# Setup of a decoder step: the block-compression weights, page loads and first gate weights arranged anew

### What does this kernel compute?

```python
def rmsnorm(x, g):
    xf = x.astype(jnp.float32)
    y = xf * lax.rsqrt(jnp.mean(xf * xf, axis=-1, keepdims=True) + EPS)
    return (y * g.astype(jnp.float32)).astype(x.dtype)

def swiglu(x, w_in, w_out):
    gate, up = jnp.split(x @ w_in, 2, axis=-1)
    return (jax.nn.silu(gate) * up) @ w_out

def compress_blocks(kv_blocks, cmp_pe, w_cmp):
    out = jnp.einsum('bnlhcd,lcde->bnhce', kv_blocks, w_cmp, preferred_element_type=jnp.float32)
    return out + jnp.einsum('lcd,lcde->ce', cmp_pe, w_cmp, preferred_element_type=jnp.float32)

# x: 512 prompt rows and 64 sample rows of 1024
x = x + 0.5 * rmsnorm(swiglu(rmsnorm(x, ffn1_pre), ffn1_w_in, ffn1_w_out), ffn1_post)
past_cmp = cache_cmp[page_table].reshape(b, npb, BLK, N_KV_HEADS, 2, ATT_HEAD_DIM)   # 64 pages of 256 KB
ckv = compress_blocks(past_cmp, cmp_pe, w_cmp)   # w_cmp: 64 x 2 x 64 x 64
```

### What was edited?

- The compression weights are loaded once: keys' weights to partitions 0 to 63 by one queue, values' weights to 64 to 127 by the other, and ScalarE copies each to the other half in eight copies.
- On ScalarE's queue the three table stores to DRAM stand ahead of the page loads of groups 0 to 3; the loads of groups 4 to 7 follow every second square.
- GpSimd adds the squares in place of VectorE.
- The load of the first gate and up weights follows the page loads at once. The gate part is rounded, and its remainder formed, at the end of setup, in the place of the operand T2; GpSimd writes T2 after the gate products.
- In the first feed-forward TensorE does all gate products of chunk 0 before the up products.
- The joining of the values' halves (`cross` for c = 1) moves behind the block's end, and the copy of the turned values (`keep_values`) behind three more remainders.

The second feed-forward keeps its order. The diff, cut to its core:

```diff
@@ -210,9 +210,22 @@
                 self.ck = rows[:, 2 * self.ncol:2 * self.ncol + 2 * N_KV * ALL_PAGES].rearrange("p (c h n) -> p c h n", c=2, h=N_KV)
-                self.s_t, self.s_k, self.s_added, self.s_vc, self.s_ck = (sem("cp_" + n) for n in ("t", "k", "added", "vc", "ck"))
+                self.s_t, self.s_k, self.s_added, self.s_vc, self.s_ck, self.s_cross = (sem("cp_" + n) for n in ("t", "k", "added", "vc", "ck", "cross"))
+                self.mm = [sem(f"cp_mm{c}") for c in range(2)]
+
+            def cross(self, dve, c, lots):
+                dve.wait_ge(self.mm[c], lots)
+                for half in range(2):
+                    r, other = slice(64 * half, 64 * half + 64), slice(64 - 64 * half, P - 64 * half)
+                    dve.tensor_copy(self.crossed[r, c, :], PS[other, 2 + 2 * c + half, 0:self.ncol]).then_inc(self.s_cross, 1)
+                dve.wait_ge(self.s_cross, 4 * c + 2)
+                for half in range(2):
+                    r = slice(64 * half, 64 * half + 64)
+                    dve.tensor_tensor(self.crossed[r, c, :], self.crossed[r, c, :], PS[r, 2 + 2 * c + half, 0:self.ncol], ALU.add).then_inc(self.s_cross, 1)
             def add(self, dve):
+                self.cross(dve, 1, 2)
+                dve.wait_ge(self.s_cross, 8)
                 for c in range(2):
@@ -254,17 +267,20 @@
             wd = at(32896, 2 * HD, HD)
-            s_pe, s_w, s_cross, s_out_of, s_pe_set = (sem("cp_" + n) for n in ("pe", "w", "cross", "set_out", "pe_set"))
+            s_pe, s_out_of, s_pe_set, s_wc = (sem("cp_" + n) for n in ("pe", "set_out", "pe_set", "w_copied"))
+            s_w = [sem(f"cp_w{c}") for c in range(2)]
             ld_p = [sem(f"cp_pages{k}") for k in range(4)]
-            mm = [sem(f"cp_mm{c}") for c in range(2)]
+            mm = pages.mm
             s_page = sem("cp_page")
...
-            def load_weights(eng, half):
-                for j in range(8):
-                    eng.dma_start(wd[64 * half:64 * half + 64, :, :].rearrange("p (c d) e -> p c d e", c=2)[:, :, 8 * j:8 * j + 8, :],
-                                  kh.rearrange("l (c d) e -> l c d e", c=2)[:, :, 8 * j:8 * j + 8, :]).then_inc(s_w, 16)
+            def weights(half, c, q):
+                return wd[64 * half:64 * half + 64, c * HD + 16 * q:c * HD + 16 * q + 16, :]
+
+            def load_weights(eng, c):
+                for q in range(4):
+                    eng.dma_start(weights(c, c, q), kh[:, c * HD + 16 * q:c * HD + 16 * q + 16, :]).then_inc(s_w[c], 16)
@@ -306,8 +322,7 @@
                         load_pages(sp, u, 0)
-                    sp.wait_ge(mm[1], 1)
-                    ahead(sp)
+                    ex.load(sp, 0)
@@ -321,19 +336,13 @@
                                           io["cmp_pe"].rearrange("a l c d -> (a l) (c d)")).then_inc(s_pe, 16)
-                    act.wait_ge(s_page, 16)
-                    for u in range(4):
-                        load_pages(act, u, 4)
                     act.wait_ge(s_fr, 10)
...
                     act.dma_start(scr_n.ap()[:, :], fr[32:32 + N_HEADS, 0:LEN_R]).then_inc(s_scr, 16)
-                    act.wait_ge(s_xt, 10)
-                    act.wait_ge(s_scr, 48)
-                    for k in range(KD):
-                        if 2 <= k < 6:
-                            load_pages(act, k + 2, 4)
-                        nrm.square(act, k)
+                    act.wait_ge(s_page, 16)
+                    for u in range(4):
+                        load_pages(act, u, 4)
                     with nc.allow_non_contiguous_dma(reason="small vectors spread over partitions"):
@@ -341,15 +350,31 @@
                                           bass.AP(io["d_skip"].tensor, half, [[0, 64], [2, 8]])).then_inc(s_small, 16)
-                    act.wait_ge(s_out_of, 16)
+                    for c in range(2):
+                        act.wait_ge(s_w[c], 64)
+                        for q in range(4):
+                            act.copy(weights(1 - c, c, q), weights(c, c, q)).then_inc(s_wc, 1)
+                    act.wait_ge(s_xt, 10)
+                    act.wait_ge(s_scr, 48)
                     for k in range(KD):
-                        act.activation(x.rows_h(k), cut(xT[:, k, :]), ACT.Copy, scale=gain(k)).then_inc(s_xh, 1)
+                        nrm.square(act, k)
+                        if k % 2:
+                            load_pages(act, 4 + k // 2, 4)
                     act.wait_ge(s_small, 64)
...
                     nrm.take_root(act)
+                    act.wait_ge(s_out_of, 16)
+                    for k in range(KD):
+                        act.activation(x.rows_h(k), cut(xT[:, k, :]), ACT.Copy, scale=gain(k)).then_inc(s_xh, 1)
+                    ex.round_first(act, 0)
+
+                @block.gpsimd
+                def _(pool):
+                    for k in range(1, KD):
+                        nrm.add(pool, k)
@@ -391,7 +416,9 @@
-                    pe.wait_ge(s_w, 256)
+                    for c in range(2):
+                        pe.wait_ge(s_w[c], 64)
+                    pe.wait_ge(s_wc, 8)
                     pe.wait_ge(s_fr, 10)
@@ -462,10 +489,6 @@
                             pages_set_out(u, c)
-                        if u < 3:
-                            nrm.add(dve, u + 1)
-                    for k in range(4, KD):
-                        nrm.add(dve, k)
                     for c in range(2):
@@ -476,15 +499,8 @@
                         dve.scalar_tensor_tensor(x.rows_l(k), cut(xT[:, k, :]), gain(k), x.rows_h_f32(k), ALU.mult, ALU.subtract).then_inc(s_xl, 1)
-                    for c in range(2):
-                        dve.wait_ge(mm[c], LOTS)
-                        for half in range(2):
-                            r, other = slice(64 * half, 64 * half + 64), slice(64 - 64 * half, P - 64 * half)
-                            dve.tensor_copy(pages.crossed[r, c, :], PS[other, 2 + 2 * c + half, 0:NCOL]).then_inc(s_cross, 1)
-                        dve.wait_ge(s_cross, 4 * c + 2)
-                        for half in range(2):
-                            r = slice(64 * half, 64 * half + 64)
-                            dve.tensor_tensor(pages.crossed[r, c, :], pages.crossed[r, c, :], PS[r, 2 + 2 * c + half, 0:NCOL], ALU.add).then_inc(s_cross, 1)
+                    ex.rest_of_first(dve, 0)
+                    pages.cross(dve, 0, LOTS)
@@ -612,6 +628,7 @@
         A_FIRST = 13824
+        A_T2 = 4 * 2304
         assert A_Y == 35328 and A_RAW + 4096 <= AW
@@ -648,7 +665,9 @@
-            def __init__(self, tag, w_in):
+            def __init__(self, tag, w_in, first_at):
+                self.w0 = [Split(f"{tag}_w0g", first_at, KD, P), Split(f"{tag}_w0u", A_EV, KD, P)]
+                self.s_w0h, self.s_w0l = ([sem(f"{tag}_w0{n}{side}") for side in range(2)] for n in ("h", "l"))
                 self.raw = [[part(f"{tag}_raw{c}{side}", A_RAW + 2048 * (1 - c) + 1024 * side, KD, P) for side in range(2)] for c in range(2)]
@@ -663,12 +682,19 @@
+            def round_first(self, act, side):
+                self.landed(act, 0, side)
+                act.copy(self.w0[side].h, self.raw[0][side]).then_inc(self.s_w0h[side], 1)
+
+            def rest_of_first(self, dve, side):
+                dve.wait_ge(self.s_w0h[side], 1)
+                dve.tensor_tensor(self.w0[side].l, self.raw[0][side], self.w0[side].h_f32, ALU.subtract).then_inc(self.s_w0l[side], 1)
+
...
-            raw = ex.raw
-            w0 = [Split(f"{tag}_w0g", A_H + 18 * T, KD, P), Split(f"{tag}_w0u", A_EV, KD, P)]
+            raw, w0, s_w0l = ex.raw, ex.w0, ex.s_w0l
             wA = Split(f"{tag}_wa", A_W, KD, P)
@@ -787,6 +812,8 @@
                     pool.wait_ge(s_sum, 2)
+                    if tail is None:
+                        pool.wait_ge(s_mm, 1)
                     pool.tensor_tensor(x.sums[x.T2], x.sums[x.T3], x.quarter(0, 0), ALU.subtract).then_inc(s_sum, 1)
@@ -856,16 +883,16 @@
                         tail.post.total(pe)
-                    for k in range(KD):
-                        if tail is not None:
+                    for k, side in ([(k, side) for k in range(KD) for side in range(2)] if tail is not None else
+                                    [(k, side) for side in range(2) for k in range(KD)]):
+                        if tail is not None and side == 0:
                             pe.wait_ge(s_xl, k + 1)
-                        for side in range(2):
-                            if k == 0:
-                                pe.wait_ge(s_w0l[side], 1)
-                            m = both_sides(k, side)
-                            if k == KD - 1:
-                                m.then_inc(s_mm, 1)
-                        if tail is not None:
+                        if k == 0:
+                            pe.wait_ge(s_w0l[side], 1)
+                        m = both_sides(k, side)
+                        if k == KD - 1:
+                            m.then_inc(s_mm, 1)
```

(29 more changed lines are left out.)

### Where does the old version spend its time?

One profiled execution on the slowest core, in us unless ns is written; L12 is line 12 of the kernel. 1 busy time (PEld: TensorE's weight loads), 2 busy tenths in 40 slices (PEclk: granted clock), 3 DMA queues, 4 the chain that ended last, 5 costly groups with the idle time before them and its releaser, 6 DMA issues. The chain is left out here.

```text
span 1828.4 us, 38678 instructions
## 1 busy us (share of the span) xinstructions
PE 1631.1 (89%) x15939; PEld 1523.8 (83%) x15939; DVE 996.0 (54%) x1715; ACT 728.3 (40%) x1168; POOL 375.0 (21%) x301
## 2 busy tenths in 40 slices
PE   3389999999979999989869898787997899999996
PEld 2379999999979999988747666565996799999996
DVE  4557777762252136735565665535436777777223
ACT  0154444441143212225346665334325544445112
POOL 0035555500000000001200001441002555551000
PEclk8689999999989999998879999888998999999998
DMA  9735555342214243321261002764321233333221
GB/s 286 254 88 158 168 167 161 90 114 84 58 52 119 71 89 80 81 68 53 81 151 49 26 2 78 244 199 125 96 66 47 70 93 93 93 96 93 80 79 52
DMA packets 260639, 189.81 MB, mean 104 GB/s; under 512 B 30020, under 2 KB 228160, under 8 KB 260323
## 3 DMA queue, kind: packets, MB, share of 16 engines
q1 hardware_dynamic: 247176, 167.13, 31.7%
q10 hardware_dynamic: 13308, 20.47, 3.6%
HBM read 176.14 MB, written 24.81 MB: 110 GB/s over the span
## 5 line engine op out<-in xcount | busy, mean ns | idle before, releaser
L889 PE MATMUL PS<-f_h_h,f_out_w_h 128*128 128x288 f32 x704 | 151.1, 296 | 0.8 <-DVE f_h_l L1113 0.8
L889 PE MATMUL PS<-f_h_h,f_out_w_l 128*128 128x288 f32 x704 | 150.7, 296 | 0.0
L889 PE MATMUL PS<-f_h_l,f_out_w_h 128*128 128x288 f32 x704 | 150.6, 295 | 0.0
L814 PE MATMUL PS<-f_x,f_wr_h 128*128 128x288 f32 x672 | 137.3, 298 | 6.5 <-DVE f_x L1051 6.5
L814 PE MATMUL PS<-f_x,f_wa_h 128*128 128x288 f32 x672 | 137.1, 298 | 4.4 <-DVE f_wa_l L1055 4.4
L814 PE MATMUL PS<-f_x,f_ws_h 128*128 128x288 f32 x672 | 137.0, 296 | 2.1 <-DVE f_e L1078 1.4
L1108 DVE TENSOR_TENSOR f_out_w_l<-f_out_raw,f_out_w_h 128x1408 fp32r<-128x1408 f32 x32 | 52.0, 1624 | 155.8 <-ACT f_out_w_h L961 155.8
L770 POOL TENSOR_TENSOR f_sr<-f_raw,f_raw 128x512 f32<-128x512 f32 x42 | 87.6, 2086 | 146.9 <-PE PS L814 146.9
L814 PEld LDWEIGHTS PS<-f_x,f_wr_h 128*128 128x128 f32 x672 | 109.2, 190 | 6.7 <-issue 6.7
L889 PEld LDWEIGHTS PS<-f_h_h,f_out_w_h 128*128 128x128 f32 x704 | 113.3, 189 | 1.3 <-DVE f_h_l L1113 1.3
L889 PEld LDWEIGHTS PS<-f_h_l,f_out_w_h 128*128 128x128 f32 x704 | 113.2, 188 | 0.0
(11 more groups left out here) (458 smaller groups left out, 4265.4 us busy)
## 6 DMA issues: line engine op xcount, KB each, us to landing
f_raw<-in_ffn_w_in SPq DMA_DIRECT2D x88, 512.0 KB, 5.3
f_out_raw<-in_ffn_w_out SPq DMA_DIRECT2D x32, 704.0 KB, 4.7
mq_raw<-in_w_in SPq DMA_DIRECT2D x20, 512.0 KB, 3.7
arena<-in_cache_slc_kv SPq DMA_DIRECT2D x40, 256.0 KB, 3.1
arena<-in_cache_cmp_kv ACTq DMA_DIRECT2D x32, 256.0 KB, 9.8
arena<-in_cache_cmp_kv SPq DMA_DIRECT2D x32, 256.0 KB, 11.1
arena<-in_cache_win_kv SPq DMA_DIRECT2D x8, 1024.0 KB, 8.6
mo_raw<-in_w_out SPq DMA_DIRECT2D x16, 512.0 KB, 4.0
```

Source lines behind the costliest of these rows:

```text
L814: m = pe.matmul(PS[:, bank, 0:HALF], a[:, k, :], b[:, k, :], start=(start and k == 0 and n == 0), stop=(k == KD // 2 - 1 and n == 2), skip ...
L889: end = pe.matmul(PS[:, 2 * c + half, 0:HALF], a[:, k, :], b[:, q, half * HALF:(half + 1) * HALF], start=(q == 0 and n == 0), stop=(q == K ...
```

### How long did it take before?

| | |
|---|---|
| time, median of 3 runs (us) | 1830.39 (1825.99 to 1837.94) |
| the profiled execution, its own time (us) | 1830.2 |
| its span (us) | 1828.4 |
| TensorE matmul busy, whole span | 1631.1 us (89%) |
| TensorE busy from 20 to 40, 40 to 60, 60 to 80, 80 to 100 us | 7.07, 0.00, 8.98, 15.48 us |
| DMA of those four stretches | 306, 361, 291, 92 GB/s |
| granted TensorE clock from 100 to 120, 120 to 130, 130 to 140 us | 0.83, 1.00, 0.83 |

### What was predicted before the run?

The prediction took setup to be bound by the way of the pages to TensorE, not by its products. Gains of 13, 3 and 3.5 us, together about 20 us, gave 1810 us, with 1801 to 1823 as the range.

### What happened to the run time?

Faster: a run takes 0.77% less time than it did.

The changed kernel takes 1817.47 us (median of 6 runs, 1813.62 to 1823.57) beside 1836.03 us of the kernel before in 6 runs (1825.99 to 1838.14). The ratio is 0.9923, with a 95% interval of 0.9900 to 0.9946: faster by 0.77%, or 14.1 us of 1830.39, give or take 4.2. The quotient of the two medians alone would be 0.9899 (18.6 us), just outside that interval. In the 31 and 13 runs of the kernel before that stand beside the experiments its median was 1830.40 and 1831.78 us, and 1817.47 is 0.9929 and 0.9922 of those, so the six runs at 1836.03 were high ones.

A forecast was written before the change was run, and what follows sets the result against it.

The forecast's parts named there:

- The first term: Setup: the last set-out of pages starts at about 80 us instead of 93.50, bounded by late page loads; 13 us gained.
- The second term: Border between setup and feed-forward: TensorE no longer waits 4.7 us for the gate remainder, of which 3 us count.
- the third: Border: TensorE's 3.5 us wait for the next remainder goes too.
- The way to the other side: Setup: held-up copies delay late pages, GpSimd's adds slow set-outs; setup loses 10 us, border gives back 7: about 1833 us.

### Why was the prediction right, and where it was not?

The forecast was 1810 us, about 20 us below the kernel before, in a range of 1801 to 1823. The time is 1817.47 us. The direction and the range held; the gain was 14.1 us in the times and 10.8 us in the traces at the first product on chunk 2 of the first feed-forward, the mark behind the changed part. The 18.6 us between the two medians of six runs come close to the forecast by luck, since those six runs of the kernel before were high ones (1836.03 us; 1830.40 in 31 others). "Faster by over 1%" had the largest chance, and the outcome lies within 1%.

In the traces the forecast's three terms, 13, 3 and 3.5 us, came out as 10.9, 3.0 and -3.1.

**The cause.** The main cause of the shorter time is that VectorE's set-outs of the pages no longer wait for squares that waited for table stores that stood behind page loads. In the kernel before, the second group was set out at 56.58 us and TensorE began to compress at 69.40. With the compression weights loaded as before, but all the rest of the change in place, it began at 57.11 us, and 7.9 of the 10.8 us at chunk 2 remained. Adds on GpSimd alone, in the kernel before, brought the start to 57.22 us, and the stores moved ahead alone to 59.50: either one cuts the chain of waits. Alone each gave less at chunk 2 (6.5 and 3.8 us): with the adds alone TensorE waited 8.17 us for GpSimd's last adds, and with the stores alone the first lot was drawn out to 30.2 us (24.0 before), with a stop of 6.64 us whose cause no run shows. That the two do more together was seen only with the border part and the new places of the late page loads and of the first gate and up loads beside them (7.9 us), not in a run of the two alone.

**The first term: the set-outs, 13 us.** The prediction bounded the gain by ScalarE's late page loads: the last pages at about 78 us, the last set-out from about 80. The last group was there at 80.63 us; the last set-out ended 10.9 us sooner than before, not 13. The mechanism was right and the size a little off: the forecast set the arrival of the last pages against the 93.50 us at which the last four copies of the set-outs began, but a fifth, of the last group's keys, comes ahead of them (five take 9.65 us, the four took 7.71). ScalarE's copies of the weights ended at 54.49 us, not at about 50. Loading the weights once, which the prediction counted among the causes without a price, is worth 2.9 us: it moved the first set-out by 7.3 us and the arrival of the last group by 3.0 (80.63 us, and 83.63 with the weights loaded twice in the old form), though the last late loads were issued no sooner (70.65 us, and 70.15).

**The second term: 3 us at the border between setup and feed-forward.** From the last set-out's end to the first feed-forward product it was 13.1 us before and is 10.1 after: 3.0 us, as forecast. It did not last.

**The step that failed** is the third: "the 3.5 us wait for the next remainder goes too". The 3.5 us were TensorE's wait for the remainder of chunk 1's gate weights. That wait went, and another of 5.73 us, for the remainder of T3, came in its place, two products of quarters later. The prediction priced the end of one wait and did not ask which came next. Behind it stood a chain that starts with the feed-forward and was no shorter than before: ScalarE scales x, GpSimd makes sums of x and of the weights one after the other, VectorE forms two remainders (118.12 to 124.12 us after). GpSimd's part took 13.8 us (104.18 to 118.01), of which 1.26 us were a wait for chunk 1's weights to land; it took 11.9 us in the kernel before, and 11.9 in the changed kernel with the old border put back. TensorE, which now needed no pause for the gate weights, ran into the end of this chain. With the old border put back, the stretch from the set-outs to chunk 2 was 47.31 us, and 46.64 with the new one; before the change it was 46.51. So the 6.5 us that the prediction counted for the border were 0.7 by that run, no more than such marks scatter (0.8 us at the last set-out between these two kernels, which are alike up to there), and nothing against the kernel before.

**Why the new wait was so long.** The remainder of T3 took 3.76 us while GpSimd's T4 sum ran (119.32 to 122.91), and 1.34 us once T4 was held back. It ended 1.21 us after T4 did. The Trainium skill, "SBUF — State Buffer", section "SBUF: two separate sides", describes a port pair that VectorE and GpSimd share, which one instruction holds to its end, and which a VectorE instruction with two SBUF inputs needs against a GpSimd instruction that reads SBUF; by that rule the remainder would wait for the end of T4 and then run its own time, and these two traces agree (3.76 us beside the sum, 1.34 us without it). Which of the two gives way was not always the same: in the changed kernel with the old border put back, T4 took 9.64 us beside six of VectorE's remainders, none of which took longer than 1.4 us. The price of this was smaller than it looks: with T4 held back chunk 2 came only 0.5 us sooner, because T4 then met another of VectorE's remainders (3.14 us; 0.68 in the changed kernel) and TensorE waited 2.98 us for the remainder of T2.

**The way to the other side**, 1833 us through copies and slow adds that hold up the late pages, did not come about, though parts of it are in the trace: the first of the late loads was issued at 51.52 us, between the copies, and GpSimd's last two adds took 4.54 us for two beside the set-outs (2.95 for the pair before).

**What stays open.** The spans of the two profiles differ by 16.9 us, of which 10.8 were there at chunk 2. The other 6.1 us lie behind, where the code is alike, and they are no effect that a run here shows: over the eight profiled kernels, that stretch took between 1673.4 and 1691.8 us, and the longest was a kernel with all of the change but the border part. Not tested either is what the earlier load of the first gate and up weights costs: its first 1 MB is issued at 63.01 to 67.45 us, ahead of the last page loads, while the DMA engines move 347 GB/s (60 to 80 us), so it may be part of why the last pages came at 80.63 us and not at about 78.

### What carries over to other kernels?

- When an engine's queue of work is in order, a small job between two large ones makes the large one wait for whatever the small job waits for. Follow such a chain to its root, here three stores behind 16 page loads, and move either end out of the way.
- Before you count a wait as gained, find what ends next behind it. If the work of the other engines in that stretch is as long as before, the wait moves and the time stays; count the stretch, not the wait.
- Where times spread by more than the change is worth, choose a mark shortly behind the changed part that the untouched code then carries along unaltered (here for 224.0 us in eight kernels), and compare traces there.

### What did the runs show of the hardware that was not expected?

- **The same code spread by 18 us.** From the first product on chunk 2 to the end the eight profiled spans leave 1680.7 us (before), 1674.6 (after), 1685.9, 1683.3, 1673.4, 1676.4, 1691.8 and 1687.7 us (the experiments, in the order of the table), each the span less the mark. The stages behind are untouched in all of them. One profile for each kernel, compared by its whole span, would have given the old border a loss of 18.7 us, where the intervals of the timed ratios with and without it overlap. The spread goes with the TensorE clock: over 31 timed runs of the kernel before, the five fastest (1821.2 to 1825.9 us) had a mean granted clock of 0.948 to 0.951 and the five slowest (1835.7 to 1839.1 us) one of 0.942 to 0.945. Which of the two brings the other is not shown.
- **TensorE paused inside the first lot at fixed places.** In the changed kernel it stopped after 135 products and then twice after 128 more, for 2.54, 1.34 and 3.03 us, with "issue" as the releaser; the set-outs that the program waits for in this lot were done at 53.16 us. In all eight kernels such stops come after 135 or 136 products and after every 128 more, or not at all. In the kernel with the stores ahead alone one such pause took 6.64 us, while the DMA engines moved 3 GB/s. The DMA view of that stretch, 77.3 to 83.9 us (queue, kind: packets, MB, share of 16 engines):

```profile
q10 hardware_dynamic: 519, 0.00, 3.5%
q8 instruction: 1, 0.02, 0.8%
```

One packet of instructions falls into the pause. The Trainium skill, "Runtime: NRT & Kernel Launch", section "Instruction fetch mechanics", says that each engine's instructions come in blocks of 256 and that crossing such a border is mostly hidden. The spacing agrees (128 products with their 128 weight loads). The hiding does not in this lot, where the pauses of these two kernels cost 1.3 to 6.6 us each; it does in the second lot of the changed kernel, whose 512 products ran through in 14.50 us. That the fetch was what TensorE waited for is argued from this, not shown by a run.

- **The form of a load mattered at equal bytes.** With the weights loaded twice, the two halves of the partitions in turn, SyncE's loads of them took a median of 24.3 us to land, ScalarE's 11.6, and the first pages were set out at 44.20 us; with each queue filling one half, as before, it was 19.6 and 13.5 us and 40.54. The four kernels with the old form of the loads, whatever else they changed, set out their first pages at 40.54 to 40.97 us.
